# A layer with retention and state space branches: re-timed groups, early weights and one summed mask in the state space stage

### What is the reference?

```python
xbc = jax.nn.silu(dwconv_centred(xbc, p['ssd_conv_w'], p['ssd_conv_b']))   # 5 taps
v = tuple(xs * dt[:, :, d]... for d in range(2))            # 0 forward, 1 backward
a = tuple((dt[:, :, d] * A[d])... for d in range(2))
# per chunk and direction (include_diag only in the forward one)
decay = jnp.exp(jnp.where(mask, acum_i - acum_j, -jnp.inf))
scores = jnp.einsum('bcign,bcjgn->bcijg', q, k)
y_intra = jnp.einsum('bcijgr,bcjgrp->bcigrp', scores[..., None] * decay, v)
y_inter = jnp.einsum('bign,bgrpn->bigrp', q, s) * jnp.exp(a)
s_new = jnp.exp(a[:, -1]) * s + jnp.einsum('bjgn,bjgrp->bgrpn', k, to_end * v)
# then: both directions added, + D * x, * silu(z), RMS norm over the group's 256 channels
```

### What does the change do?

- `stage_p` now issues the DMAs of the first `wx` and `wz` behind that of `wdt` on POOL; `wz` and `wx` are allocated ahead of `stage_p`. The loads at the head of `stage_s` are gone.
- POOL adds the backward decays onto the forward ones in `Dec` (`decay_sums`). `masked` waits for that sum and multiplies once, for 128x512 instead of 128x1024, and `outputs` has one product of `Ms` per head instead of two: four matmuls fewer per chunk.
- The gate's units come one block of slots earlier (slots 3, 7, 11, 15), those of slot 15 behind the first two back states. Group G+1's `conv(3)` and its last `z_silu` stand in ACT's slot 15. `finish` comes two slots later than before, that of pairs 6 and 7 inside the next group's scan, and the output stores follow.
- The forward states run one chunk further ahead. Four (not three) stand in the scan, most others at the end of a slot behind the taps, and `scores` stands ahead of them.
- The back states use banks 5 and 4 instead of 0 and 1, and `Sb32` has four buffers instead of two. `exponents`, `decays` and `decay_sums` of chunks 0 and 1 are issued during the scan.
- `skip_weights(G+1)` moves from the scan to slot 6 of group G, with two buffers of `dD` and an own scratch tile.

```diff
 def on_pool():
     pool.dma_start(out=wdt[:], in_=w_in_v[:, :, 12288:12352]).then_inc(*ct.slot("wdt", 0, 0))
+    pool.dma_start(out=wx[0][:], in_=w_in_v[:, :, 8192 + 16 * 128:8192 + 17 * 128]).then_inc(*ct.slot("ws", 0, 0, 0))
+    pool.dma_start(out=wx[1][:], in_=w_in_v[:, :, 8192:8320]).then_inc(*ct.slot("ws", 1, 0, 1))
+    pool.dma_start(out=wz[:], in_=w_in_v[:, :, 6144:6400]).then_inc(*ct.slot("ws", 2, 0, 4))
...
-Sb32 = [sb("Sb32_%d" % i, [128, 256], F32, ph) for i in range(2)]
+Sb32 = [sb("Sb32_%d" % i, [128, 256], F32, ph) for i in range(4)]
...
-Ms = [sb("Ms%d" % i, [128, 2, 4, 128], BF16, ph) for i in range(2)]
+Ms = [sb("Ms%d" % i, [128, 4, 128], BF16, ph) for i in range(2)]
...
-dD = sb("dD", [128, 2, 4, 128], BF16, ph)
+dD = [sb("dD%d" % i, [128, 2, 4, 128], BF16, ph) for i in range(2)]
+dDt = sb("dDt", [128, 4, 128], F32, ph)
...
-        out = [("p", g, k, b) for b in ((0, 1), (2,), (3,), (4,))[j]]
+        out = [("p", g, k, b) for b in ((0, 1), (2,), (3, 4), ())[j]]
     elif k == 3:
-        out = [("p", g, k, j)]
+        out = [("p", g, k, b) for b in ((0,), (1,), (2, 3), ())[j]]
     if c >= 4 and c % 4 < 3:
         out.append(("t", g, c // 4 - 1, c % 4))
-    if c in (7, 11, 15):
-        out += [("z", g, (c - 7) // 4, 0), ("z", g, (c - 7) // 4, 1)]
+    if c % 4 == 3:
+        out += [("z", g, c // 4, 0), ("z", g, c // 4, 1)]
...
+fwd_steps, raw_steps = (1, 2, 3, 6), (8, 10, 11, 13, 15)
...
+def bbank(s):
+    return bank(5 - s % 2)
...
-            pe.matmul(o, lhsT=x, rhs=dD[:, 0, r, :], start=False, stop=False, skip_group_check=True)
-            pe.matmul(o, lhsT=x, rhs=dD[:, 1, r, :], start=False, stop=False, skip_group_check=True)
-            pe.matmul(o, lhsT=x, rhs=Ms[c % 2][:, 0, r, :], start=False, stop=False, skip_group_check=True)
-            ins = pe.matmul(o, lhsT=x, rhs=Ms[c % 2][:, 1, r, :], start=False, stop=True, skip_group_check=True)
+            pe.matmul(o, lhsT=x, rhs=dD[g % 2][:, 0, r, :], start=False, stop=False, skip_group_check=True)
+            pe.matmul(o, lhsT=x, rhs=dD[g % 2][:, 1, r, :], start=False, stop=False, skip_group_check=True)
+            ins = pe.matmul(o, lhsT=x, rhs=Ms[c % 2][:, r, :], start=False, stop=True, skip_group_check=True)
...
                     exponents(G, c + 2)
                 if c < 15:
                     inter(G, c + 1)
-                if c < 14:
+                outputs(G, c)
+                if c >= 4 and c % 4 == 0:
                     fwd_state(G, c + 3)
-                if c >= 2 and c % 2 == 0:
-                    squares(G, c // 2 - 1)
-                outputs(G, c)
-            for u in slot_units(G + 1, c):
+            new = slot_units(G + 1, c)
+            for u in new:
                 if u[0] == "p":
                     project(u)
                 elif u[0] == "t":
                     transposes(u)
-                else:
+            if G >= 0:
+                if c >= 2 and c % 2 == 0:
+                    squares(G, c // 2 - 1)
+                if c < 14 and (c % 4 != 3 or G == 7):
+                    scores(G, c + 2)
+                if c < 13 and c % 4 != 3:
+                    fwd_state(G, c + 4)
+            if c == 15 and G < 7:
+                back_state(G + 1, 0)
+                back_state(G + 1, 1)
+            for u in new:
+                if u[0] == "z":
                     z_unit(u)
-            if G >= 0 and c < 14:
-                scores(G, c + 2)
-        if G < 7:
-            z_unit(("z", G + 1, 3, 0))
-            z_unit(("z", G + 1, 3, 1))
-        if G >= 0:
-            squares(G, 7)
+                    if u[3] == 0 and G >= 0 and c < 14:
+                        scores(G, c + 2)
         if G == 7:
+            squares(7, 7)
             break
         g = G + 1
-        for s in range(17):
-            back_state(g, s)
-            if s in (2, 4, 6):
-                fwd_state(g, s // 2 - 1)
-            if s in (6, 8, 10, 12, 14) and g < 7:
-                project(("p", g + 1, 0, (s - 6) // 2))
         if g == 0:
             pe.wait_ge(*ct.at("sconst", 2))
         exponents(g, 0)
+        for s in range(17):
+            if s >= 2:
+                back_state(g, s)
+            if s in fwd_steps:
+                fwd_state(g, fwd_steps.index(s))
+            if s == 8 and G >= 0:
+                squares(G, 7)
+            if s in raw_steps and g < 7:
+                project(("p", g + 1, 0, raw_steps.index(s)))
+            if s == 9:
+                exponents(g, 1)
         scores(g, 0)
         inter(g, 0)
-        exponents(g, 1)
         scores(g, 1)
 def on_act():
...
             if G >= 0:
                 if c < 14:
                     decays(G, c + 2)
-                if c >= 2 and c % 2 == 0:
-                    root(G, c // 2 - 1)
-            new = slot_units(G + 1, c)
-            for u in new:
+                if c >= 3 and c % 2 == 1:
+                    root(G, (c - 3) // 2)
+                if c < 14:
+                    fwd_copy(G, c + 2)
+            if c % 4 == 3 and G < 7:
+                conv(G + 1, c // 4)
+            for u in slot_units(G + 1, c):
                 if u[0] == "p":
                     raw_copy(u)
                 elif u[0] == "t":
                     xb_copy(u)
-            if G >= 0 and c < 14:
-                fwd_copy(G, c + 2)
+                else:
+                    z_silu(u)
             if G >= 0 and c % 2 == 1:
                 square(G, c // 2)
-            if c in (3, 7, 11) and G < 7:
-                conv(G + 1, c // 4)
-            for u in new:
-                if u[0] == "z" and c < 15:
-                    z_silu(u)
         if G == 7:
             root(7, 7)
             break
         g = G + 1
-        conv(g, 3)
-        for blk in (2, 3):
-            for fc in range(2):
-                z_silu(("z", g, blk, fc))
-        if G >= 0:
-            root(G, 7)
         for s in range(1, 17):
             back_copy(g, s)
-            if s in (5, 7):
-                fwd_copy(g, (s - 5) // 2)
-            if s in (6, 8, 10, 12, 14) and g < 7:
-                raw_copy(("p", g + 1, 0, (s - 6) // 2))
-        decays(g, 0)
-        decays(g, 1)
+            if s in (4, 5):
+                fwd_copy(g, s - 4)
+            if s == 6:
+                decays(g, 0)
+            if s == 9 and G >= 0:
+                root(G, 7)
+            if s - 1 in raw_steps and g < 7:
+                raw_copy(("p", g + 1, 0, raw_steps.index(s - 1)))
+            if s == 12:
+                decays(g, 1)
 def on_dve():
     def tap(g, k, kk):
...
-        dve.wait_ge(*ct.at("Dec", g, c, 1))
+        dve.wait_ge(*ct.at("Dsum", g, c))
         if c >= 2:
             dve.wait_ge(*ct.at("ymm", g, c - 2))
         elif g > 0:
             dve.wait_ge(*ct.at("ymm", g - 1, 14 + c))
-        dve.tensor_tensor(out=Ms[c % 2][:].rearrange("p d r i -> p (d r) i"), in0=bank(4)[:, 0:128].unsqueeze(1).broadcast_to([128, 8, 128]),
-                          in1=Dec[c % 2][:].rearrange("p d (r i) -> p (d r) i", r=4), op=ALU.mult).then_inc(*ct.step("Ms", g, c))
+        dve.tensor_tensor(out=Ms[c % 2][:], in0=bank(4)[:, 0:128].unsqueeze(1).broadcast_to([128, 4, 128]),
+                          in1=Dec[c % 2][:, 0, :].rearrange("p (r i) -> p r i", r=4), op=ALU.mult).then_inc(*ct.step("Ms", g, c))
...
                 if c < 15:
                     masked(G, c + 1)
                     scaled_inter(G, c + 1)
-                if c < 14:
+                if j == 0 and c >= 4:
                     fwd_update(G, c + 3)
-                if c >= 2 and c % 2 == 0:
-                    finish(G, c // 2 - 1)
+                if c >= 4 and c % 2 == 0:
+                    finish(G, c // 2 - 2)
                 if c % 2 == 1:
                     gated(G, c // 2)
             if G < 7 and j < 3:
                 if j == 0:
                     tap(G + 1, k, 0)
                 tap(G + 1, k, j + 1)
-        if G >= 0:
-            finish(G, 7)
+            if G >= 0 and c < 13 and j < 3:
+                fwd_update(G, c + 4)
         if G == 7:
+            finish(7, 6)
+            finish(7, 7)
             break
         for s in range(17):
             back_update(G + 1, s)
-            if s in (2, 4, 6):
-                fwd_update(G + 1, s // 2 - 1)
+            if s == 1 and G >= 0:
+                finish(G, 6)
+            if s == 12 and G >= 0:
+                finish(G, 7)
+            if s - 1 in fwd_steps:
+                fwd_update(G + 1, fwd_steps.index(s - 1))
         masked(G + 1, 0)
         scaled_inter(G + 1, 0)
...
+    def decay_sums(g, c):
+        pool.wait_ge(*ct.at("Dec", g, c, 1))
+        pool.tensor_tensor(out=Dec[c % 2][:, 0, :], in0=Dec[c % 2][:, 0, :], in1=Dec[c % 2][:, 1, :], op=ALU.add).then_inc(*ct.step("Dsum", g, c))
...
     ins.then_inc(*ct.step("pad", 0))
     for G in range(-1, 8):
         for c in range(16):
+            if G >= 0 and c < 13:
+                fwd_x(G, c + 4)
             if G >= 0 and c < 14:
```

(20 more changed lines are left out.)

83 lines of the change are left out of this document (41 added, 42 removed).

### Where does the old version spend its time?

One profiled execution on the slowest core, in us unless ns is written; L12 is line 12 of the kernel. 1 busy time (PEld: TensorE's weight loads), 2 busy tenths in 40 slices (PEclk: granted clock), 3 DMA queues, 4 the chain that ended last, 5 costly groups with the idle time before them and its releaser, 6 DMA issues.

```text
span 2613.3 us, 37545 instructions; the slowest of 8 cores (2584.7 to 2613.3 us)
## 1 busy us (share of the span) xinstructions
PE 2048.6 (78%) x11496; PEld 1005.0 (38%) x11496; DVE 1374.8 (53%) x1891; ACT 1072.6 (41%) x1886; POOL 575.7 (22%) x616
## 2 busy tenths in 40 slices
PE   7729989989896368778687786768778574999996
PEld 7614444444444123333233333333333231444442
DVE  0262545555553367767576776867767570111125
ACT  0123445353532245545455464544546342232213
POOL 0002333333331031121312213121221310001225
PEclk9759999999986788878787797978888677999999
DMA  5372104040100401111110111101110017356232
GB/s 157 112 170 33 19 20 56 21 57 21 29 21 21 61 9 22 22 18 19 16 25 15 24 19 18 19 15 25 19 22 11 8 24 211 66 123 158 58 145 113
DMA packets 161921, 131.84 MB, mean 50 GB/s; under 512 B 40210, under 2 KB 152850, under 8 KB 161299
## 3 DMA queue, kind: packets, MB, share of 16 engines
q1 hardware_dynamic: 93090, 97.86, 11.9%
q0 software_dynamic: 68640, 31.59, 10.8%
HBM read 134.27 MB, written 26.74 MB: 62 GB/s over the span
## 4 chain that ended last, share of the span: by engine, by line
PE 53%; DVE 17%; issue 13%; ACT 8%; DMA 4%; POOL 2%; POOLq 2%; DVEq 1%; SPq 1%; ACTq 0%
PE ps_all L1628 7%; PE ps_all L1073 7%; PE ps_all L379 6%; PE ps_all L368 4%; PE ps_all L1620 4%; PE ps_all L1082 4%; PE ps_all L195 3%; DVE s_acc L1363 3%; PE ps_all L1097 3%; PE ps_all L1095 2%; DVE s_Ms L1373 2%; POOLq L129 2%; DVE s_gi L1382 2%; PE ps_all L401 1%; DMA s_wst<-w_ret_o 1%
## 5 line engine op out<-in xcount | busy, mean ns | idle before, releaser
L1073 PE MATMUL ps_all<-s_hT,s_wxS 128*128 128x512 bf16 (+1 forms) x1216 | 320.9, 419 | 109.0 <-DVE s_Sf L1438 47.3
L1363 DVE SCALAR_TENSOR_TENSOR s_acc<-s_raw,s_vecs,s_acc 128x2308 f32<-128x2308 f32 (+1 forms) x128 | 328.0, 2563 | 7.5
L379 PE MATMUL ps_all<-s_wR,s_hT 128*128 128x512 bf16 x1088 | 258.7, 390 | 12.1 <-ACT s_Gs L543 11.8
L1628 PE MATMUL ps_all<-s_yB,s_wo 128*128 128x512 bf16 x1024 | 234.0, 382 | 22.6 <-ACT s_wo L1653 22.6
L1073 PEld LDWEIGHTS ps_all<-s_hT,s_wxS 128*128 128x128 bf16 x1216 | 124.2, 110 | 254.3 <-issue 168.8
L1248 ACT ACTIVATE s_raw<-ps_all 128x512 f32<-128x512 f32 (+1 forms) x152 | 85.2, 561 | 308.1 <-PE ps_all L1073 305.1
L1373 DVE TENSOR_TENSOR s_Ms<-ps_all,s_Dec 128x1024 bf16<-128x1024 f32 x128 | 156.1, 1219 | 81.0 <-PE ps_all L1108 52.1
L1502 POOL TENSOR_TENSOR s_xwf<-s_XB,s_wall 128x256 bf16<-128x256 bf16 x136 | 103.8, 764 | 410.5 <-PE ps_all L1180 409.9
L1502 POOL TENSOR_TENSOR s_xwb<-s_XB,s_wall 128x256 bf16<-128x256 bf16 x136 | 118.7, 883 | 281.2 <-ACT s_XB L1290 149.6
L1082 PE MATMUL ps_all<-s_hT,s_wzS 128*128 128x512 bf16 x512 | 137.2, 429 | 49.4 <-ACT s_szT L1267 41.6
L379 PEld LDWEIGHTS ps_all<-s_wR,s_hT 128*128 128x128 bf16 x1088 | 106.4, 100 | 139.1 <-issue 42.6
(11 more groups left out here) (208 smaller groups left out, 3856.5 us busy)
## 6 DMA issues: line engine op xcount, KB each, us to landing
s_wst<-w_mod SPq DMA_DIRECT2D x12, 1024.0 KB, 5.2
s_xt<-x SPq DMA_DIRECT2D x16, 512.0 KB, 4.2
s_wR<-w_in POOLq DMA_DIRECT2D x8, 1024.0 KB, 13.1
yrT_scr<-s_yT SPq DMA_DIRECT2D x32, 256.0 KB, 2.4
s_wxS<-w_in POOLq DMA_DIRECT2D x32, 256.0 KB, 4.4
ysT_scr<-s_ysT SPq DMA_DIRECT2D x64, 128.0 KB, 1.9
s_yB<-yrT_scr SPq DMA_DIRECT2D x4, 2048.0 KB, 17.5
s_wst<-w_ret_o SPq DMA_DIRECT2D x32, 256.0 KB, 3.1
```

Of the source, the lines that this page charges most:

```text
L379: ins = pe.matmul(ps, lhsT=hT[:, kc, tt * 128:(tt + 1) * 128], rhs=wR[2 if kind == "v" else 3][:, kc, :], start=(kc == 0), stop=(kc == 7))
L1073: ins = pe.matmul(ps[:, 0:w], lhsT=wx[k % 2][:, kc, :], rhs=hT[:, kc, t0:t0 + w], start=(kc == 0), stop=(kc == 7))
L1363: dve.scalar_tensor_tensor(out=acc[:, u:2308], in0=raw[k % 2][:, u + kk:2308 + kk], scalar=wk, in1=acc[:, u:2308], op0=ALU.mult, op1=ALU.a ...
L1628: ins = pe.matmul(bank(u % 2), lhsT=wo[n % 2][:, kc, f * 128:(f + 1) * 128], rhs=yB[:, tb, kc, :], start=(kc == 0), stop=(kc == 15))
```

### How long did it take before?

| | |
|---|---|
| runs shown, us | 2615.11 (median), 2610.62, 2617.4 |
| profiled execution, us | 2614.35 |
| its span on the slowest core (core 7), us | 2613.3 |
| spans of the eight cores, us | 2584.7 to 2613.3 |
| mean granted clock, by core | 0.861 to 0.877 |
| instructions | 37545 |
| PE, DVE, ACT, POOL busy on core 7, us | 2048.6, 1374.8, 1072.6, 575.7 |

### Did it help?

Faster: a run takes 7.3% less time than it did.

| | before | after |
|---|---|---|
| median of runs, us | 2613.17 (2610.62 to 2617.4) | 2423.7 (2422.33 to 2486.0) |
| ratio to before, 95% interval | 1 | 0.9272 [0.9253, 0.929] |
| profiled execution, its span, us | 2614.35, 2613.3 | 2422.33, 2421.2 |

The forecast was 2414 us with a range of 2345 to 2490.

What follows compares the result with a forecast made beforehand. No engine was full; DVE and PE shared the slots' burden, and waits by order alone cost time. Gains of 167 (periods), 20.5, 8.6 and 4 made 200 us, so a time of 2414 us, range 2345 to 2490.

Steps and rivals of the forecast that it cites:

- Early weights: Stage start: loads issued behind `wdt` land before PE's first projection, which no longer waits for them; 20.5 us gained.
- The end: Group's end: DVE no longer waits for ACT's `root(7)` before the next scan; 21.8 to 6.8, 15.0 us gained.
- The scan: Each group's scan: 25.7 us plus 4.9 of added work and stall, less 2.8 of idle time, 27.8.
- 1.5 us of stall for the gate: In the scan: forward state 0 waits for the gate's `z_silu`, behind `conv(3)`; 1.5 us.
- in both: In the scan: the five projections move by a few steps and count in before and after alike; no term.
- The slots: The 16 slots: DVE busy 77.4, other idle 5.7, waits 7.5, sums 7.0; 97.6 us instead of 109.7.
- the 7.5 of waits: In the slots: PE's second gate unit delays `inter`, 1 to 3 us for each of four blocks; 7.5 taken.
- The sum: In the slots: halved masks save DVE 8.6 us; 14 POOL sums cost it 0.5 each, 7.0.
- The rival in which it costs DVE's full length: Sums on POOL cost DVE their whole length, 18.4 us instead of 8.0; time 2487, chance 0.11.
- Group 0: Between group 0's last tap and its scan's start: 8.6 us off, 0.5 left.
- The last group: Its slots lose 8.0 us on DVE, but PE is nearer its limit: 4 gained; its scan 0.
- Rival 1: In the slots PE takes over and they only fall to 105 us; time 2466, chance 0.18.

Runs made afterwards that it cites:

- `b_finish7`: The kernel before with only each group's last root and finish moved into the next scan; 2590.32 us, ratio 0.9907.
- `b_gates`: `b_finish7` with each block's gate units one block earlier and back states 0 and 1 ahead of the last pair; 2544.38 us, ratio 0.9745.
- `a_scan`: The changed kernel with the scan's forward states, forward copies and projections mostly in later steps; 2420.88 us, ratio 0.9261.
- the fill: The changed kernel with an added POOL memset of 128x1024 bf16 per chunk, behind the sum; 2420.09 us, ratio 0.9261.
- `a_nosum`: The changed kernel without the sum on POOL: mask 128x1024 on DVE, two products per head on PE; 2418.62 us, ratio 0.9216.
- `a_finish_early`: The changed kernel with squares, roots and finishes back in their old slots, the last pair staying in the scan; ratio 0.9638.

### Why was the prediction right, and where not?

The time was 9.7 us above the forecast (0.4%). The forecast's mechanism held: waits by order alone went, and the period shrank by what stood at the group's end and in the slots. Several of its terms did not hold. That the total is so close is partly luck: the scan cost 18 us more than forecast and the slots 13 us less.

1. *Early weights, 20.5.* From `wdt`'s issue to the first projection 76.0 fell to 53.1: 22.9. The stage now waits for its start, as predicted (PE's idle time there ends with the start of the stage, no longer with a load). On cost 0 for `wdt`: nothing was seen, as the stage begins 53.1 us behind `wdt`'s issue and in before 55.5 (from 814.14 to 869.63).
2. *The end, 21.8 to 6.8.* It measured 7.3. Right in place and size, and `b_finish7` and `b_gates` show that both halves of the argument (root's turn, and the place behind the gates) were needed: 2.5 and 6 us of the period.
3. *The scan, 27.8.* It measured 30.4, the term that was most under-sized. DVE's busy time there was right (20.5 forecast, 20.2 measured); its idle time was not (7.3 and 10.2). The prediction put 1.5 us of stall for the gate and left the five projections "in both"; `exponents(1)`, which also moves into the scan, has no term in it. Measured are six waits for back states, 6.6 us in all, where the scan of before had four, 1.1 us: 1.40 at the gate, 1.33 behind `exponents(1)`, 3.5 behind the next two projections. This reading is from the trace; `a_scan`, which spreads the projections, brings the six waits to five of 4.3 us, and no run moved `exponents(1)` alone. 2.6 x 7 = 18 us.
4. *The slots, 97.6.* They measured 95.7 in this period, 94.6 to 96.0 in seven. Its parts: DVE busy 77.4 + 7.0 = 84.4 forecast, 85.45 measured; waits and gaps 13.2 forecast, 10.25 measured, of which the 7.5 of waits came out as 7.5, on `scaled_inter` as said. The reasons were less right. `finish` was put at its own 9.0 us of waits; taken back alone it costs 13.6 in the slots. The order of `scores` was to help and did not. No run takes back the forward states' lead of one chunk by itself.
5. *The sum, 8.6 saved for 7.0 paid in the slots.* Measured 8.6 for 5.4, and the 3 us of DVE hardly reach the period: without any sum the kernel is as fast or faster. The estimate of the port was near (0.5; measured 0.34 of busy time, and about 0.4 of time for a second add), its worth was not. That POOL and DVE "do not run side by side" was too wide: masks kept their 683 ns beside the sums, and the fill cost nothing. The rival in which it costs DVE's full length, 1.15 us, is refuted in this kernel. The sum itself takes 1608 ns on average, not 1.15 us: POOL pays the conflict too, off the path.

   The GPSIMD Engine Reference of the Trainium skill (sections Engine selection, Key points) asks for two-input elementwise work to stand on VectorE and names the conflict over SBUF. The runs agree: the add lengthens DVE's products with two inputs in SBUF (682 to 901 ns), and the kernel without the sum on GpSimd is the fastest here (0.9192).
6. *Group 0, 8.6.* 77.3 became 70.8: 6.5. The idle time at its end did go (the copy follows the last tap), but the row of its last four taps begins 60.6 us behind the first projection, not 58.2, and is 0.3 us longer.
7. *The last group, 4.* 100.7 became 98.4: 2.3. Its scan was to gain and pay alike and took 2.2 more, its slots gave 1.4 instead of 4, and 3.1 came behind them. It shrinks by 7 us more if the forward steps of the scan are later or the sum is gone. Why is open; the clock granted in its slots was 0.71 here and 0.86 on a core of `a_nosum`, and which of the two, clock or length, leads is not shown.
8. *The preparation.* `wdt`'s issue came 3.4 us later than in the profile of before, which is within what the cores differ by in either.

Against the core of the earlier trace rows: -22.9 - 6.5 - 163.4 - 2.3 + 3.4 - 0.4 = -192.1, the difference of the spans; the forecast had 200.

Rival 1 (PE takes over, slots of 105) did not come: the clock granted in the slots rose from 0.87 to 0.94, and PE's busy time there fell from 87.7 to 81.0 us, with 47 matmul records fewer. The reason given against it, that the clock rises where the end's idle time goes, is at most a small part. `b_gates` has the short end too, and its seven slot stretches on one core had 0.83 to 0.90, 0.88 on average, against 0.86 in before. `a_finish_early`, with a short end and the slots' old waits, has 0.88 as well. The rest of the rise came only where those waits went.
